# An encoder layer's last projection, its logits and its expert router in another order

## The chip, the cores and the metric

One Trainium2 chip, one core of it. The metric is the device time of one execution of the whole program in microseconds (us). PE is the matrix engine, DVE the vector engine, ACT the scalar engine, POOL the general one, SP the engine that issues most of the DMA transfers.

## What is computed

Two encoder layers over 256 tokens of width 1024, in float32. Each has a mixer of three kinds of attention, gated, summed and multiplied by `w_o`, and then a mixture of 16 SwiGLU experts in 4 groups: the group with the largest logit, and in it the two experts with the largest logits.

```python
def hybrid_mixer(xn, w_in, ...):
    ...
    merged = (jax.nn.sigmoid(ga) * (ya @ w_pa) + jax.nn.sigmoid(gb) * (yb @ w_pb)
              + jax.nn.sigmoid(gc) * (yc @ w_pc))
    return merged @ w_o

def hierarchical_moe(xn, wg, bg, we, be, w1, w3, w2):
    ...
    g_logits = (xf @ wg).astype(jnp.float32) + bg.astype(jnp.float32)
    g_prob = jax.nn.softmax(g_logits, axis=-1)
    g_sel = jnp.argmax(g_logits, axis=-1)
    g_gate = jnp.take_along_axis(g_prob, g_sel[:, None], axis=-1)
    e_logits = ((xf @ we).astype(jnp.float32) + be.astype(jnp.float32)).reshape(N, N_GROUPS, EXPERTS_PER_GROUP)
    e_logits = jnp.take_along_axis(e_logits, g_sel[:, None, None], axis=1)[:, 0]
    top_v, top_i = lax.top_k(e_logits, TOP_K)
    top_w = jax.nn.softmax(top_v, axis=-1) * g_gate
    ...
    for e in range(N_EXPERTS):
        h = jax.nn.silu(xf @ w1[e]) * (xf @ w3[e])
        out = out + combine[:, e:e + 1] * (h @ w2[e])

def reference(...):
    for l in range(DEPTH):
        h = h + hybrid_mixer(rmsnorm(h, norm_mix[l]), ...)
        h = h + hierarchical_moe(rmsnorm(h, norm_ffn[l]), ...)
    return rmsnorm(h, norm_final)
```

## The kernel before

Every engine has its own program, written out by hand; they meet at semaphores. The mixer's programs of all engines follow one list, `TIMELINE`, of steps (a unit of the input projection, a branch product, `m_parts`, `out`, `turn_h`, `logit`), so an engine's order of work is the order of that list and, inside a step, of the code.

Products with weights are done in three passes: a weight piece in `ring` is rounded to `w_hi` by ACT (`split_hi`, L1337), DVE subtracts to get `w_lo` (`split_lo`, L1649), and PE adds hi x hi, hi x lo and lo x hi. A unit or a quarter of `w_o` (256 columns) is split in two halves, each 128x1024. Semaphores `hi_s` and `lo_v` count these halves. In the step of unit n both engines split what unit n + 2 needs; the four quarters of `w_o` follow the last unit (number `N_UNITS - 1`) in the same count. SP waits on `lo_v` before it loads something new over a slot of `ring`, the first ten weight tiles of the experts (2 MB each) among it, and it issues its transfers in a fixed order.

The merged activations are made in four parts. For each of the last four gates PE makes a branch product (L1038), DVE the gated value (L1796) and the sum (L1803), ACT rounds it to `m_hi` (L1507) and DVE subtracts to get `m_lo` (L1690). Quarter n of the output needs all four parts: parts 1 and 2 with the first half of its weights, parts 3 and 4 with the second. Its products with the hi half are L1068, those with `w_lo` L1076: 24 for each of the two token tiles (`tt`), of 256 columns each. DVE adds half of the result to h (L1823; the last quarter by token tile, L1816).

From h, PE turns each quarter (`turn_h`, `turn_last`, L786 for the last), ACT or DVE copies it back (L1521, L1682), and PE makes the 20 logits (`logit`, L775; in the trace each product of these and of the branch products shows as two). ACT and DVE make the root of the mean square beside it. The router is one chain of small DVE operations on `sm` (L1835 to L1875); `chain` lets the next wait for the one before. It ends in `asg`, 1 where a token goes to an expert. PE sums over `asg` to get ranks (L1092 to L1096), DVE adds them to `pos` and makes `sel` for 4 experts, one matrix for each token tile (L1886). PE gathers the tokens with it (`gather`, L1113) and starts the expert pairs (L1168, L1148, L1215). Between logits, ranks and gather PE runs 18 and 4 products with no use for the result (`keep_running`, L792).

## Time and profile before

| | us |
|---|---|
| median of 3 runs | 1104.47 |
| lowest, highest | 1102.85, 1104.99 |
| the profiled execution | 1103.65 |
| its span, first to last instruction | 1101.8 |
| busy: PE, weight loads, DVE, ACT, POOL | 1062.5, 781.7, 543.8, 368.1, 117.7 |
| mean granted clock of PE | 0.996 |
| moved by DMA | 305.79 MB, 278 GB/s over the span |

The times of the table's middle rows come from one profiled execution. A busy PE is one that has a product under way; a product of 256 columns shows as 0.28 us though the next starts 0.12 us later. So work on PE is best read from the starts. The granted clock is 1.0 at 2.4 GHz and 0.5 at 1.2 GHz.

### The profile page before, as it was taken

The page shows a single profiled execution, that of the slowest core. Times are in us where ns is not written, and L with a number is a line of the kernel's source. Part 1 is how long each engine was busy: PE and PEld are TensorE (multiplying, and loading weights), DVE is VectorE, ACT ScalarE, POOL GpSimd, SP SyncE. Part 2 cuts the span into 40 slices and gives each one's busy share as a digit, 9 for nine tenths or more (in the row PEclk, how much of TensorE's full clock was granted, in tenths as well). Part 3 has the DMA queues.
Part 4 walks back from the last instruction along what each step waited for, and adds up shares of the span by engine and source line. Part 5 has one row for each costly group of instructions (what it writes and reads, how often), then busy time and mean ns, then how long its engine had stood idle before and what let it go on. Part 6 is the DMA issues. An engine that isn't in the chain of part 4 may idle for free.

```text
span 1101.8 us, 17770 instructions
## 1 busy us (share of the span) xinstructions
PE 1062.5 (96%) x7173; PEld 781.7 (71%) x7185; DVE 543.8 (49%) x965; ACT 368.1 (33%) x730; POOL 117.7 (11%) x103
## 2 busy tenths in 40 slices
PE   6999999999989999999989999999999999999997
PEld 5988889999974545454569988899999745454543
DVE  4486876444445323233365868764444453232333
ACT  5475654323431111111164655543234311111112
POOL 2232330010010000000012323200100100000000
PEclk9999999999999999999999999999999999999999
DMA  9894433436686999999977543335266869999993
GB/s 308 276 310 153 149 125 110 192 115 255 256 329 281 429 426 428 427 426 427 372 252 243 168 153 129 121 134 191 99 252 254 351 278 429 428 428 426 427 426 115
DMA packets 71106, 305.79 MB, mean 278 GB/s; under 512 B 4272, under 2 KB 22800, under 8 KB 58288
## 3 DMA queue, kind: packets, MB, share of 16 engines
q1 hardware_dynamic: 69568, 302.95, 70.3%
q0 software_dynamic: 880, 0.63, 0.5%
q8 instruction: 59, 0.97, 0.4%
q10 hardware_dynamic: 576, 1.05, 0.3%
q14 instruction: 23, 0.19, 0.0%
HBM read 303.96 MB, written 3.04 MB: 279 GB/s over the span
## 4 chain that ended last, share of the span: by engine, by line
PE 84%; DVE 8%; ACT 4%; issue 3%; DMA 1%; SPq 0%; DVEq 0%; ACTq 0%
PE bank L859 29%; PE bank L1148 11%; PE bank L1215 10%; PE bank L1168 10%; PE bank L1038 6%; PE bank L1113 3%; DVE w_lo L1649 2%; PE bank L1231 2%; ACT w_hi L1337 1%; PE bank L1068 1%; PE bank L1233 1%; DVE sm L1738 1%; PE bank L929 1%; DMA ring<-in_w_in 1%; PE bank L963 1%
## 5 line engine op out<-in xcount | busy, mean ns | idle before, releaser
L1649 DVE TENSOR_TENSOR w_lo<-ring,w_hi 128x1024 fp32r<-128x1024 f32 x148 | 188.4, 1286 | 170.7 <-ACT w_hi L1337 170.4
L859 PE MATMUL bank<-xn_hi,w_hi 128*128 128x256 f32 x832 | 210.3, 290 | 0.5 <-DVE xn_lo L1670 0.5
L1337 ACT ACTIVATE w_hi<-ring 128x1024 fp32r<-128x1024 f32 x148 | 154.7, 1056 | 161.0 <-PE bank L859 142.7
L859 PE MATMUL bank<-xn_lo,w_hi 128*128 128x256 f32 x832 | 204.3, 283 | 0.0
L859 PEld LDWEIGHTS bank<-xn_hi,w_hi 128*128 128x128 f32 x832 | 159.0, 191 | 6.1 <-issue 3.3
L859 PEld LDWEIGHTS bank<-xn_lo,w_hi 128*128 128x128 f32 x832 | 159.2, 191 | 0.2
L859 PE MATMUL bank<-xn_hi,w_lo 128*128 128x256 f32 x832 | 116.8, 283 | 0.6 <-DVE w_lo L1649 0.6
L859 PEld LDWEIGHTS bank<-xn_hi,w_lo 128*128 128x128 f32 x832 | 107.3, 192 | 0.8 <-DVE w_lo L1649 0.8
L1937 DVE SCALAR_TENSOR_TENSOR y_lo<-bank,sm,y_hi 128x512 fp32r<-128x512 f32 x34 | 25.5, 749 | 99.6 <-ACT y_hi L1569 99.6
L1215 PE MATMUL bank<-ring,zone_t 128*64 128x512 f32 x320 | 71.3, 596 | 0.0
L1569 ACT ACTIVATE y_hi<-bank,sm 128x512 fp32r<-128x512 f32 x34 | 23.4, 687 | 104.1 <-PE bank L1215 101.2
L1913 DVE SCALAR_TENSOR_TENSOR zone_t<-bank,sm,zone_t 128x512 f32<-128x512 f32 (+1 forms) x17 | 12.5, 735 | 84.7 <-ACT zone_t L1545 84.7
L1931 DVE SCALAR_TENSOR_TENSOR zone_y<-bank,sm,zone_t 128x256 f32<-128x256 f32 x32 | 21.9, 684 | 62.9 <-PE bank L1148 62.9
L1550 ACT ACTIVATE zone_t<-bank 128x256 f32<-128x256 f32 x16 | 6.1, 383 | 138.5 <-PE bank L1183 138.5
L1215 PEld LDWEIGHTS bank<-ring,zone_t 128*64 128x64 f32 x320 | 21.9, 137 | 40.5 <-issue 40.2
L1468 ACT ACTIVATE zone_p<-bank,sm 128x256 f32<-128x256 f32 x64 | 29.5, 471 | 59.4 <-DVE sm L1744 34.5
L859 PE MATMUL bank<-w_hi,xn_hi 128*128 128x512 f32 (+1 forms) x128 | 47.2, 376 | 1.8 <-ACT zone_b L1437 1.3
L859 PE MATMUL bank<-w_hi,xn_lo 128*128 128x512 f32 (+1 forms) x128 | 45.6, 365 | 0.0
L1038 PE MATMUL bank<-zone_y,ring 128*128 128x256 f32 x192 | 44.1, 379 | 0.0
L1947 DVE TENSOR_TENSOR h<-bank,h 128x512 f32<-128x512 f32 x68 | 42.2, 683 | 2.6 <-PE bank L1233 0.5
L1215 PE MATMUL bank<-early,zone_t 128*64 128x512 f32 x128 | 43.4, 598 | 0.0
L1545 ACT ACTIVATE zone_t<-bank,sm 128x512 f32<-128x512 f32 (+1 forms) x17 | 11.5, 676 | 90.1 <-PE bank L1168 86.5
(295 smaller groups left out, 1853.9 us busy)
## 6 DMA issues: line engine op xcount, KB each, us to landing
ring<-in_w SPq DMA_DIRECT2D x56, 2048.0 KB, 19.4
early<-in_w SPq DMA_DIRECT2D x32, 2048.0 KB, 17.4
ring<-in_w_in SPq DMA_DIRECT2D x31, 2048.0 KB, 8.8
tenth<-in_w SPq DMA_DIRECT2D x11, 2048.0 KB, 16.1
ring<-in_w_o SPq DMA_DIRECT2D x8, 1024.0 KB, 8.4
ring<-in_w_in SPq DMA_DIRECT2D x4, 1024.0 KB, 7.1
ring<-in_w_pa SPq DMA_DIRECT2D x2, 2048.0 KB, 7.9
ring<-in_w_pb SPq DMA_DIRECT2D x2, 2048.0 KB, 8.6
```

Of the source, the lines that this page charges most:

```text
L859: last = pe.matmul(o, lhs, rhs, start=(first and k == ks[0] and w is w_h and x_ is xn_hi3), stop=(done and low == 1 and k == ks[-1]))
L1038: last = pe.matmul(bank[0][:, c2 * T:c2 * T + T], w[:, k, c * P:c * P + P], y_of[br][:, k, :], start=(k == 0), stop=(k == kk - 1))
L1113: last = pe.matmul(bank[banks[step]][:, (c % 2) * T:(c % 2) * T + T], xh_parts[part][:, tt, c * P:c * P + P], sel[tt][:, :], start=(part = ...
L1148: last = pe.matmul(bank[5 + 2 * part][i * CAP:i * CAP + CAP, 0:T], xgT[k // 4][:, k % 4, at:at + CAP], cols, start=(k == 0), stop=(k == KD ...
L1168: last = pe.matmul(o[i * CAP:i * CAP + CAP, :], tokens[:, at:at + CAP], w[i][:, k, :], start=(k == 0), stop=(k == KD - 1))
L1215: last = pe.matmul(bank[6 + dh][i * CAP:i * CAP + CAP, :], hT[:, f, i * CAP:i * CAP + CAP], w[i][:, f, dh * 512:dh * 512 + 512], start=(f ...
L1337: nc.scalar.activation(part_of(w_hi, n, half), weights_of(n, half), ACT.Copy).then_inc(S["hi_s"], 1)
L1468: last = nc.scalar.activation(prob[:, s, tt, :], o[:, tt * T:tt * T + T], ACT.Exp, bias=bias, scale=SCALE, accum_out=acc)
L1569: nc.scalar.activation(y_hi[:, dh * 512:dh * 512 + 512], bank[6 + dh][:, :], ACT.Copy, scale=gate_of).then_inc(S["m_y_s"], 1)
L1649: V.tensor_tensor(part_of(w_lo, n, half), weights_of(n, half), part_of(w_hi, n, half).bitcast(F32), ALU.subtract).then_inc(S["lo_v"], 1)
L1937: V.scalar_tensor_tensor(y_lo[:, dh * 512:dh * 512 + 512], bank[6 + dh][:, :], gate_of, y_hi[:, dh * 512:dh * 512 + 512].bitcast(F32), ALU ...
L1947: V.tensor_tensor(hs, bank[(6 if dh else 2) + tt][:, :], hs, ALU.add).then_inc(S["m_add_v"], 1)
```

## The change

Four things. (1) The first quarter of the output is made by weight halves: both token tiles with the first half, then both with the second; tile 1 goes to bank 7, and DVE adds the tiles to h one by one. DVE makes `w_lo` of the second quarter behind the last part of `m_lo` instead of ahead of the last gated value. (2) Of the logits that stood ahead of the last four products of the last quarter, the second tile's part 2 and part 3 go behind them. (3) In the router, the mask and its addition are one operation, `V.max` gives the eight largest values of each token tile's 16 at once, and the positions of both are found from it; the copy of the counts goes behind the selection. (4) The first gather starts with the first tile's selection and takes the products by token tile.

```diff
+        top8 = e16[3][:, :, 0:8]
...
@@ PE: the first quarter
+                            for half in range(2):
+                                w_h, w_l = part_of(w_hi, u, half), part_of(w_lo, u, half)
+                                pe.wait_ge(S["hi_s"], l * (2 * N_SPLIT) + 2 * u + half + 1)
+                                for tt in range(TT):
+                                    o = bank[7 if tt else 1][:, 0:256]
+                                    for k in range(4 * half, 4 * half + 4):
+                                        if tt == 0 and k % 2 == 0:
+                                            pe.wait_ge(S["m_lo_v"], l * 4 + k // 2 + 1)
+                                        for m in (m_hi3, m_lo3):
+                                            pe.matmul(o, m[:, k, tt * P:tt * P + P], w_h[:, k - 4 * half, :],
+                                                      start=(k == 0 and m is m_hi3), stop=False)
+                                    if tt == 0:
+                                        pe.wait_ge(S["lo_v"], l * (2 * N_SPLIT) + 2 * u + half + 1)
+                                    for k in range(4 * half, 4 * half + 4):
+                                        last = pe.matmul(o, m_hi3[:, k, tt * P:tt * P + P], w_l[:, k - 4 * half, :],
+                                                         start=False, stop=(k == KD - 1))
+                            last.then_inc(S["out_pe"], 1)
+                            continue
@@ PE: the logits
                                 if n == 3 and tt == 1 and half == 1:
-                                    logit(l, 2)
-                                    logit(l, 3, (0,))
+                                    logit(l, 2, (0,))
...
                     elif kind == "turn_h" and n == 3:
+                        logit(l, 2, (1,))
                         turn_last(l, 1)
...
                     elif kind == "logit" and n == 3:
-                        logit(l, 3, (1,))
+                        logit(l, 3)
@@ PE: gather
-                    if step == 0:
-                        pe.wait_ge(S["m_sel_v"], g + l + 1)
-                    if banks[0] != banks[2]:
+                    at_once = banks[0] != banks[2]
+                    if at_once:
                         if step == 0:
                             pe.wait_ge(S["h_lo_p"], l * 5 + 5)
-                    elif step < 2:
+                            pe.wait_ge(S["m_sel_first"], l + 1)
+                    elif step == 0:
+                        pe.wait_ge(S["m_sel_v"], g + l + 1)
...
                     for c in (2 * step, 2 * step + 1):
-                        for part in range(2):
-                            for tt in range(TT):
+                        for tt in range(TT):
+                            if at_once and c == 0 and tt == 1:
+                                pe.wait_ge(S["m_sel_v"], g + l + 1)
+                            for part in range(2):
@@ DVE
                     if kind == "unit":
-                        split_lo(n + 2, l)
+                        if n < N_UNITS - 1:
+                            split_lo(n + 2, l)
                     elif kind == "m_parts":
...
+                        if n == 3:
+                            split_lo(N_UNITS + 1, l)
...
                         dve.wait_ge(S["out_pe"], l * 4 + n + 1)
+                        if n == 0:
+                            for tt in range(TT):
+                                hs = h3[:, tt, 0:256]
+                                last = V.scalar_tensor_tensor(hs, bank[7 if tt else 1][:, 0:256], 0.5, hs, ALU.mult, ALU.add)
+                            last.then_inc(S["h_v"], 1)
+                            continue
@@ DVE: the router
-                V.tensor_tensor(g4a, lg4, col(s2[4], 4), ALU.subtract).then_inc(S["rd_v"], 1)
...
-                chain(V.tensor_tensor(goh, goh, col(s2[5], 4), ALU.is_equal))
-                chain(V.tensor_scalar(goh, goh, -NEG, NEG, ALU.mult, ALU.add))
-                chain(V.tensor_tensor(e16[0].rearrange("p t (g e) -> p t g e", g=N_GRP),
-                                      lg16.rearrange("p t (g e) -> p t g e", g=N_GRP),
-                                      goh.unsqueeze(3).broadcast_to([P, TT, N_GRP, PER_GRP]), ALU.add))
-                def first_max(dst, value, src):
-                    chain(V.tensor_reduce(value, src, AX_X, ALU.max))
+                chain(V.tensor_tensor(goh, goh, col(s2[5], 4), ALU.not_equal))
+                chain(V.scalar_tensor_tensor(e16[0].rearrange("p t (g e) -> p t g e", g=N_GRP),
+                                             goh.unsqueeze(3).broadcast_to([P, TT, N_GRP, PER_GRP]), NEG,
+                                             lg16.rearrange("p t (g e) -> p t g e", g=N_GRP), ALU.mult, ALU.add))
+                V.tensor_tensor(g4a, lg4, col(s2[4], 4), ALU.subtract).then_inc(S["rd_v"], 1)
+                for tt in range(TT):
+                    last = V.max(top8[:, tt, :], e16[0][:, tt, :])
+                chain(last)
+                for nth in range(2):
                     for tt in range(TT):
-                        last = V.scalar_tensor_tensor(dst[:, tt, :], src[:, tt, :], value[:, tt:tt + 1],
+                        last = V.scalar_tensor_tensor(e16[1 + nth][:, tt, :], e16[0][:, tt, :], top8[:, tt, nth:nth + 1],
                                                       cf[:, C_W16:C_W16 + 16], ALU.is_equal, ALU.mult)
-                    chain(last)
-                    chain(V.tensor_reduce(s2[5], dst, AX_X, ALU.max))
-                    chain(V.tensor_tensor(dst, dst, col(s2[5], 16), ALU.is_equal))
-                first_max(e16[1], s2[6], e16[0])
-                chain(V.scalar_tensor_tensor(e16[0], e16[1], NEG, e16[0], ALU.mult, ALU.add))
-                first_max(e16[2], s2[7], e16[0])
+                chain(last)
+                chain(V.tensor_reduce(s2[5], e16[1], AX_X, ALU.max))
+                chain(V.tensor_tensor(e16[1], e16[1], col(s2[5], 16), ALU.is_equal))
+                chain(V.scalar_tensor_tensor(e16[2], e16[1], NEG, e16[2], ALU.mult, ALU.add))
+                chain(V.tensor_reduce(s2[5], e16[2], AX_X, ALU.max))
+                chain(V.tensor_tensor(e16[2], e16[2], col(s2[5], 16), ALU.is_equal))
...
-                V.tensor_copy(cnt, bank[5][:, 32:48]).then_inc(S["pos_v"], 1)
-                dve.wait_ge(S["pos_v"], l + 1)
...
                 select(0)
+                V.tensor_copy(cnt, bank[5][:, 32:48]).then_inc(S["pos_v"], 1)
```

The program for DVE at the end of the mixer, from the third of the four `m_lo` parts, before (L1649 is `w_lo`, L1796 and L1803 the gated value and the sum, L1690 `m_lo`, L1823 the addition to h):

```order
L1690 TENSOR_TENSOR m_lo<-xh,m_hi 128x512
L1649 TENSOR_TENSOR w_lo<-ring,w_hi 128x1024 x2
L1796 SCALAR_TENSOR_TENSOR zone_s<-zone_s,bank 128x512
L1803 TENSOR_TENSOR xh<-xh,zone_s 128x512
L1690 TENSOR_TENSOR m_lo<-xh,m_hi 128x512 x2
L1649 TENSOR_TENSOR w_lo<-ring,w_hi 128x1024 x2
L1823 SCALAR_TENSOR_TENSOR h<-bank,h 128x2x256
```

and after (L1670, L1820, L1827, L1712 and L1849 are the same lines there):

```order
L1712 TENSOR_TENSOR m_lo<-xh,m_hi 128x512
L1820 SCALAR_TENSOR_TENSOR zone_s<-zone_s,bank 128x512
L1827 TENSOR_TENSOR xh<-xh,zone_s 128x512
L1712 TENSOR_TENSOR m_lo<-xh,m_hi 128x512 x2
L1670 TENSOR_TENSOR w_lo<-ring,w_hi 128x1024 x4
L1849 SCALAR_TENSOR_TENSOR h<-bank,h 128x256 x2
```

The two `w_lo` pieces ahead of the gated value have moved behind both `m_lo` parts, where four stand in a row, and the addition is in two.

On PE, at the end of the last quarter, before (L775 and L776 logits, the first two ahead of the `w_lo` products L1076 and L1092, L786 and L787 the turn of tile 1, L792 and L793 `keep_running`):

```order
L775 MATMUL bank<-cur,zone_y 128x20 x4
L775 MATMUL bank<-cur,zone_s 128x20 x2
L1076 MATMUL bank<-w_lo,m_hi 128x256 x4
L786 MATMUL bank<-cf,h 128x128 x2
L775 MATMUL bank<-cur,zone_s 128x20 x2
L792 MATMUL bank<-cb 128x512 x18
```

and after:

```order
L776 MATMUL bank<-cur,zone_y 128x20 x2
L1092 MATMUL bank<-w_lo,m_hi 128x256 x4
L776 MATMUL bank<-cur,zone_y 128x20 x2
L787 MATMUL bank<-cf,h 128x128 x2
L776 MATMUL bank<-cur,zone_s 128x20 x4
L793 MATMUL bank<-cb 128x512 x18
```

Four of the six logit products ahead of the `w_lo` products have moved: two to the place before the turn, two behind it.

## Rows read from the trace of the kernel before

**Rows 1.** The page: chain that ended last, share of the span by engine

```profile
PE 84%; DVE 8%; ACT 4%; issue 3%; DMA 1%; SPq 0%; DVEq 0%; ACTq 0%
```

**Rows 2.** Windows, layer 0's experts: engines' busy us, PE clock, DMA share, GB/s

```profile
331.00:341.00 10.00, 10.00 (x59) 4.42 (x59) 8.98 (x27) 1.54 (x3) 0.00 (x0) 1.00 0.19 39
511.00:531.00 20.00, 19.59 (x122) 9.19 (x120) 6.94 (x16) 1.78 (x4) 0.00 (x0) 1.00 1.01 427
```

**Rows 3.** Timeline, PE, layer 0's first quarter: start, us, line, [idle before]

```profile
283.89 1.89 PE L1038 MATMUL bank<-zone_y,ring 128*128 128x256 f32 x8
...
285.43 0.47 PE L1068 MATMUL bank<-w_hi,m_hi 128*128 128x256 f32 x1
...
289.15 0.36 PE L1068 MATMUL bank<-w_hi,m_hi 128*128 128x256 f32 x1 [1.95 <-DVE m_lo L1690]
...
295.14 0.28 PE L1068 MATMUL bank<-w_hi,m_hi 128*128 128x256 f32 x1
```

**Rows 4.** Timeline, DVE, the same stretch

```profile
285.66 1.23 DVE L1649 TENSOR_TENSOR w_lo<-ring,w_hi 128x1024 fp32r<-128x1024 f32 x1 [2.07 <-ACT w_hi L1337]
286.81 0.68 DVE L1796 SCALAR_TENSOR_TENSOR zone_s<-zone_s,bank 128x512 f32<-128x512 f32 x1
...
288.31 1.36 DVE L1690 TENSOR_TENSOR m_lo<-xh,m_hi 128x512 fp32r<-128x512 f32 x2
```

**Rows 5.** Windows of 2 us, layer 0's first quarter and layer 1's router

```profile
292.00:294.00 2.00, 2.00 (x12) 2.00 (x12) 0.00 (x0) 0.00 (x0) 0.00 (x0) 0.56 1.03 426
872.00:874.00 2.00, 2.00 (x5) 0.66 (x5) 1.63 (x11) 1.05 (x2) 0.46 (x1) 0.50 0.97 410
```

**Rows 6.** Timeline, PE, layer 1: first quarter, its last half, second quarter

```profile
837.73 0.47 PE L1068 MATMUL bank<-w_hi,m_hi 128*128 128x256 f32 x1
...
843.08 0.28 PE L1068 MATMUL bank<-w_hi,m_hi 128*128 128x256 f32 x1
...
845.96 0.28 PE L1068 MATMUL bank<-w_hi,m_hi 128*128 128x256 f32 x1
```

**Rows 7.** Timeline, PE, layer 0: the first logits

```profile
308.56 1.07 PE L775 MATMUL bank<-cur,zone_y 128*128 128x20 f32 x8 [0.88 <-ACT zone_y L1521]
```

**Rows 8.** Timeline, PE, layer 0: the end of the last quarter

```profile
316.37 0.97 PE L775 MATMUL bank<-cur,zone_y 128*128 128x20 f32 x8
...
317.63 0.72 PE L1076 MATMUL bank<-w_lo,m_hi 128*128 128x256 f32 x4
318.87 0.44 PE L786 MATMUL bank<-cf,h 128*128 128x128 f32 x2 [0.52 <-DVE h L1816]
319.82 0.62 PE L775 MATMUL bank<-cur,zone_s 128*128 128x20 f32 x4 [0.52 <-DVE zone_s L1682]
```

**Rows 9.** Timeline, DVE, layer 1: the router

```profile
871.80 0.38 DVE L1835 SCALAR_TENSOR_TENSOR sm<-bank,sm,cur 128x20 f32<-128x20 f32 x2 [0.62 <-PE bank L775]
...
872.41 0.17 DVE L1842 TENSOR_TENSOR sm<-sm 128x8 f32<-128x8 f32 x1
872.50 0.35 DVE L1844 SCALAR_TENSOR_TENSOR sm<-sm,cf 128x4 f32<-128x4 f32 x2
...
874.07 0.38 DVE L1859 SCALAR_TENSOR_TENSOR sm<-sm,cf 128x16 f32<-128x16 f32 x2
874.49 0.19 DVE L1862 TENSOR_REDUCE sm<-sm 128x2 f32<-128x32 f32 x1
...
877.24 0.17 DVE L1875 COPY sm<-bank 128x16 f32<-128x16 f32 x1
877.45 0.76 DVE L1886 TENSOR_TENSOR sel<-cf,sm 128x256 fp32r<-128x256 f32 x2
```

**Rows 10.** Timeline, PE, layers 0 and 1: the products that keep it running

```profile
320.50 3.83 PE L792 MATMUL bank<-cb 128*128 128x512 bf16 x17
...
871.90 4.90 PE L792 MATMUL bank<-cb 128*128 128x512 bf16 x17 [0.22 <-issue]
```

**Rows 11.** The shuffle's line: ns min/median/max, first and last start us

```profile
L1710 DVE STREAM_SHUFFLE zone_c<-zone_s x10: 725/741/753, 66.5 to 699.0; 128x512 f32<-128x512 f32 x10
```

More of the change, by code:

```diff
@@ L436, in build @@
             lam_v lam_pe lam_s gains_pe gain1_v final_v
-            sq part_s std_s xh_v turned x_hi_s x_lo_v sq2 ss_v rstd_v h_hi_s h_lo_p m_rs m_rs_s turned_h turned_first hT_in_s hT_in_v
+            sq part_s std_s xh_v turned x_hi_s x_lo_v sq2 ss_v rstd_v h_hi_s h_lo_p m_sel_first m_rs m_rs_s turned_h turned_first hT_in_s hT_in_v
             hi_s lo_v v_pe half_pe unit_pe unit_s swap_v cos_p sin_p rope_v vstep bias_p
@@ L1063, in _ @@
                                 for k in range(4 * half, 4 * half + 4):
-                                    if n == 0 and tt == 0 and k % 2 == 0:
-                                        pe.wait_ge(S["m_lo_v"], l * 4 + k // 2 + 1)
                                     for m in (m_hi3, m_lo3):
@@ L1099, in gather @@
                 def gather(g, step, banks=(0, 1, 0, 1)):
-                    if step == 0:
-                        pe.wait_ge(S["m_sel_v"], g + l + 1)
-                    if banks[0] != banks[2]:
+                    at_once = banks[0] != banks[2]
+                    if at_once:
                         if step == 0:
                             pe.wait_ge(S["h_lo_p"], l * 5 + 5)
-                    elif step < 2:
+                            pe.wait_ge(S["m_sel_first"], l + 1)
+                    elif step == 0:
+                        pe.wait_ge(S["m_sel_v"], g + l + 1)
+                    if not at_once and step < 2:
                         pe.wait_ge(S["m_xgT_v"], g * 4)
-                    else:
+                    elif not at_once:
                         pe.wait_ge(S["m_xgT_v"], g * 4 + step - 1)
                     for c in (2 * step, 2 * step + 1):
-                        for part in range(2):
-                            for tt in range(TT):
+                        for tt in range(TT):
+                            if at_once and c == 0 and tt == 1:
+                                pe.wait_ge(S["m_sel_v"], g + l + 1)
+                            for part in range(2):
                                 last = pe.matmul(bank[banks[step]][:, (c % 2) * T:(c % 2) * T + T],
@@ L1868, in _ @@
+                chain(V.tensor_reduce(s2[5], e16[1], AX_X, ALU.max))
[3 more added lines that the diff above has]
+                chain(V.tensor_tensor(e16[2], e16[2], col(s2[5], 16), ALU.is_equal))
                 V.tensor_tensor(asg, e16[1], e16[2], ALU.add).then_inc(S["asg_v"], 1)
                 dve.wait_ge(S["asg_v"], l + 1)
-                V.tensor_tensor(s2[2], s2[7], s2[6], ALU.subtract).then_inc(S["rd_v"], 1)
+                V.tensor_tensor(s2[2], top8[:, :, 1], top8[:, :, 0], ALU.subtract).then_inc(S["rd_v"], 1)
@@ L1888, in select @@
                                                bc(pos[:, tt, e0:e0 + 4].unsqueeze(2), [P, 4, CAP]), ALU.is_equal)
+                        if tt == 0 and e0 == 0:
+                            last.then_inc(S["m_sel_first"], 1)
                     last.then_inc(S["m_sel_v"], 1)
@@ L1989, in _ @@
                 V.tensor_copy(of_row[:, :, N_EXP + 1], cf[:, C_TOK:C_TOK + TT]).then_inc(S["of_row_v"], 1)
+                dve.wait_ge(S["pos_v"], l + 1)
                 thr = cf[:, C_THR:C_THR + N_THR]
```

## The prediction, made before the changed kernel was run

> **What bounds the kernel now.** I read the page first: the span is 1101.8 us, and the chain that ended last is matrix work for 84% of it, with 8% on DVE [rows 1]. Then the stretches of the expert stage. There PE is busy throughout, and so is the DMA: 427 GB/s from 341 us on. Which of them sets the pace? PE is busy in all of the ten us from 331 on and in 19.6 of the 20 us from 511 on, and the chain of waits names no transfer there. Between 331 and 341 us the DMA moves only 39 GB/s [rows 2]: its ten prefetched tiles have landed, and the next is released by the first expert products. So the stream of weights starts again when PE gets there. It is no fixed point in time, and whatever brings PE to the experts earlier moves the whole stage. What the change can win is therefore the shift of the first expert product in each of the two layers, and it is won twice.
>
> The change touches the way to that point at three places: the first quarter of the product with w_o, the logits behind the last quarter, and the router on DVE. I read each by its timeline in layer 0 or 1 (one operation follows another there), and the other layer beside it.
>
> **Place 1, the first output quarter.** Before, PE starts it at 285.43, runs the 12 products of token tile 0 with the first half of the weights, and idles 1.95 us until 289.15, when DVE has written the third part of m_lo [rows 3]. DVE is late because it first makes w_lo for the *next* quarter: it waits for its w_hi until 285.66 and starts the last gated sum (L1796) at 286.81, while PE's branch product, for which that sum is meant, ended at 283.89 + 1.89 = 285.78. The two m_lo parts follow from 288.31 [rows 4]. In layer 1 the same picture: quarter 0 from 837.73 to 845.96, 8.23 us [rows 6]. In layer 0 it lasts from 285.43 to 295.14, 9.71 us [rows 3], since from 290 to 294 us the granted clock is near one half, 1.2 GHz (0.56 in the row, with the products behind the idle 1.95 us) [rows 5].
>
> After, PE has 24 products with the first half of the weights, of both token tiles, ahead of the first that needs m_lo part 3. At full clock 24 take 845.96 - 843.08 = 2.88 us, 0.12 each [rows 6]; with 0.19 for the start (the first product after a change of operand, by the two layers' first eight) PE asks for part 3 at 285.43 + 3.07 = 288.50 and for part 4 at 288.98. DVE, with the w_lo pieces behind m_lo, can start the sum at about 285.83, 0.98 earlier, so its m_lo parts run from 287.33 and 288.01 and end at 288.0 and 288.7. No wait is left, by a margin of 0.3 us. The quarter is then 48 x 0.12 + 0.19 = 5.95 us. Saved: layer 1, 8.23 - 5.95 = **2.28 us**; layer 0, 9.71 - 5.95 = **3.76 us**, of which 1.5 is the clock, if it stays full with the idle time gone.
>
> What the move costs: w_lo of quarter 1 (two pieces of 1.23 us [rows 4]) now ends at about 291.1, and PE, starting quarter 1 at 291.4, wants its first half at 292.5 and its second at 294: hidden, by over 1 us. SyncE waits for the second of these pieces before it refills that slot with an expert tile, behind which three more loads stand. It is released some 4 us later than now, but the queue then still holds about 5 MB (w_o quarter 3 and two tiles), 12 us at 427 GB/s, so the stream has no hole, and these tiles are wanted 30 us later. The addition to h of quarter 0 is now two of 128x256. The wide one is like L1796, 0.68 [rows 4]; a pair of 128x256 takes 0.76 in the selections [rows 9]. I take + 0.1. It counts, because ScalarE's squares, w_hi and the copy for the first logits hang on it, and PE waits 0.88 us for that copy before its first logits [rows 7]. Net: 3.66 and 2.18 us.
>
> **Place 2, the logits.** Ahead of the last four products of the last quarter stand the logits of part 2 for both token tiles and of part 3 for tile 0: three equal pieces from 316.37 to 317.63, 0.42 each. After those four, PE idles 0.52 us for the addition to h, and 0.52 us more for DVE's copy of the turned tile [rows 8]. After the change only one piece, part 2 of tile 0, stands ahead of them. The other two go into the two idle times of 0.52, one into each, which cover them by 0.1. All that hangs on the last four products, the roots on ScalarE too, comes 2 x 0.42 = **0.84 us** earlier. If the cover were too short, what sticks out would be at most 0.1 a layer.
>
> **Place 3, the router.** From the first logit sum (871.80) to the first selection (877.45) it is 5.65 us of small DVE steps in layer 1, nearly each waiting for the one before [rows 9]. Such a dependent step is 877.45 - 877.24 = 0.21 us; a pair of independent scalar_tensor_tensor and its link is 874.49 - 874.07 = 0.42, also 0.21 each; the independent subtraction g4a costs 0.09 (872.41 to 872.50) and costs that in its new place too. Gone: the tensor_scalar folded into its successor, two maxima by tensor_reduce, and the copy of the counts ahead of the selection: 4 x 0.21 = 0.84. That copy goes to where DVE waits for the gather (over 1 us idle), and its reader, the list of overfull experts, comes later. New: two MAX, one for each token tile. No row shows a MAX. The nearest is a tensor_reduce over 32 columns, one such small step, 0.21; a cheapest price is 0.09, that of the independent subtraction, and a dear one 0.74, that of L1710, a shuffle of 128x512 [rows 11]. I take 0.21, since it reads 16 columns: 0.42 for the pair (0.18 to 1.5). Net **0.42 us** a layer.
>
> The Trainium skill describes MAX8 in "Vector Engine (DVE) Microarchitecture Reference", section "The match/index hardware and the swap-based sort pattern", as a streaming sort with one pass over the elements. With the fixed 75 ns and 1.04 ns a column of the section "Measured stream behaviour on trn2", my estimate by that page is 0.1 us for each MAX, and the net by it 0.62 instead of 0.42 us a layer. No run here shows it yet.
>
> The gather: before, PE starts when both selections stand. After, it may run two products with the first tile's selection while DVE, 0.35 us, makes the second: 2 x 0.12 = **0.24 us**. Place 3 gives 0.66 us a layer.
>
> **Sum.** Layer 0: 3.66 + 0.84 + 0.66 = 5.16. Layer 1: 2.18 + 0.84 + 0.66 = 3.68. One thing comes off: in layer 1 the granted clock is 0.50 from 872 to 874 us [rows 5], so the 18 products that keep PE running last 4.90 us from 871.90, where layer 0 needs 3.83 [rows 10], and already hold up the ranks by about 0.2 us. If that stays, the 0.21 us won before the ranks is lost there. 8.84 - 0.21 = **8.6 us**. The profiled execution took 1103.65 us for its span of 1101.8; minus 8.6 that is 1095.0. The median of the three runs, 1104.47, stands 0.8 higher, so 1095.8 us.
>
> **The rivals.**
> - *The clock of the router in layer 1 recovers as well.* For: PE's two idle times before it shrink from 0.52 to 0.1 us. Against: what fills them are small products, and layer 0 had the same idle time and no fall. Worth 0.43 us at the logits, 0.15 at the ranks and the 0.21: gain 9.4, **1095.0 us**.
> - *The fall of the clock moves instead of going.* The same 1.95 us of idle time brought it down in layer 0 and not in layer 1, so idle time alone does not decide; a new one behind the logits of layer 0, or one that stays at the output, costs 0.6 to 1.5 us: gain about 7.2, **1097.3 us**. The Trainium skill ("TensorE: Matmul & The Clock Gate", "Part 1: The HAM clock gate") says that the gate's watching runs free of the kernel's own timing; the difference between the layers agrees.
> - *DVE does not get ahead.* If the sum started at 286.81 as now, PE would ask for part 4 at 288.98 and get it at 289.7: 0.7 us lost a layer. Against it stands the end of the branch product, 285.78. Gain 7.3, **1097.2 us**.
> - *Slower.* MAX is a slow program. Place: twice on the router's chain in each layer. Four of them must lose 8.6 us, so the sign turns where one costs 0.21 + 8.6/4 = 2.4 us, three times the shuffle of 512 columns, for 16; at 3 us each the kernel takes **1107 us**. Only that the operation is unseen speaks for it.
>
> **How the numbers follow.** Forecast 0.42; clock of the router recovers too 0.28; the clock falls elsewhere 0.17; DVE not ahead 0.08; a shortfall below 5 us that I can't name 0.03; slower 0.02. The range takes in the first four, the prices of MAX (0.5 us down, 2.2 up, though the top is far from 16 columns) and 1 us of scatter of a median (the three runs span 2.1 us): 1093.9 to 1098.4. A measurement here tells about 0.2%, 2.2 us, from no change. All named gains are over 7 us, so faster 0.96, same 0.02, slower 0.02.
>
> **What would show it.** PE without idle time in quarter 0, which lasts 5.95 us in both layers; DVE's last gated sum right behind the branch product; a granted clock of 1.0 at the output of layer 0; the last four products directly behind 0.4 us of logits; from the first logit sum to the first selection 5.2 us; two gather products ahead of the second selection. The forecast is wrong if PE waits for w_lo in quarter 1, if a MAX is over 0.5 us, or if the expert stage begins to wait for its tiles.

## The result and the profile after

| | before | after |
|---|---|---|
| median, us | 1104.73 (1102.85 to 1105.46, 4 runs) | 1093.17 (1092.44 to 1093.92, 4 runs) |
| profiled execution, us | 1103.65 | 1093.38 |
| span, us | 1101.8 | 1091.5 |
| mean granted clock | 0.996 | 0.998 |

The ratio is 0.9898, with a 95% interval of 0.9881 to 0.9915. The medians differ by 11.6 us (9.4 to 13.1 by the interval), where 8.6 were forecast, and the median lies 0.7 us below the range given. The direction and the places were right; the amount was not.

The page of the changed kernel, its span, PE's share and the chain that ended last:

```profile
span 1091.5 us, 17766 instructions
...
PE 1058.3 (97%) x7173; PEld 779.2 (71%) x7185; DVE 543.4 (50%) x965; ACT 368.3 (34%) x730; POOL 117.8 (11%) x103
...
PE 84%; DVE 7%; ACT 4%; issue 3%; DMA 1%; DVEq 0%; SPq 0%; ACTq 0%
```

DVE has 7% of the chain where it had 8% [rows 1]. The stretches of the experts, shifted by what layer 0 won, against [rows 2] (us, PE, weight loads, DVE, ACT, POOL, then clock, DMA share, GB/s):

```profile
321.30:331.30 10.00, 10.00 (x62) 5.87 (x63) 7.70 (x24) 0.00 (x0) 0.00 (x0) 1.00 0.37 157
505.00:525.00 20.00, 19.60 (x122) 9.30 (x120) 6.97 (x16) 1.83 (x4) 0.00 (x0) 1.00 1.00 426
```

PE stays full and the stream at 426 GB/s: the expert stage did not notice. From the first expert product of layer 0 to layer 1's first output quarter it is 506.51 us before and after. So each layer's gain is read between the start of its first output quarter and its first expert product.

**Place 1.** PE in layer 0, against [rows 3]:

```profile
283.52 1.89 PE L1039 MATMUL bank<-zone_y,ring 128*128 128x256 f32 x8
285.06 0.47 PE L1056 MATMUL bank<-w_hi,m_hi 128*128 128x256 f32 x1
...
288.12 0.28 PE L1056 MATMUL bank<-w_hi,m_hi 128*128 128x256 f32 x1
...
291.00 0.28 PE L1085 MATMUL bank<-w_hi,m_hi 128*128 128x256 f32 x1
```

No row carries idle time, and the quarter lasts 291.00 - 285.06 = 5.94 us (5.95 forecast, 9.71 before). In layer 1 it is 5.94 too (8.23 before). DVE in the same stretch, against [rows 4]:

```profile
285.45 0.69 DVE L1820 SCALAR_TENSOR_TENSOR zone_s<-zone_s,bank 128x512 f32<-128x512 f32 x1 [4.41 <-PE bank L1039]
286.24 0.69 DVE L1827 TENSOR_TENSOR xh<-xh,zone_s 128x512 f32<-128x512 f32 x1
286.97 1.36 DVE L1712 TENSOR_TENSOR m_lo<-xh,m_hi 128x512 fp32r<-128x512 f32 x2
288.24 2.35 DVE L1670 TENSOR_TENSOR w_lo<-ring,w_hi 128x1024 fp32r<-128x1024 f32 x2
```

The sum now waits for the branch product alone and starts 0.39 us after the first product of the quarter (1.38 before); both `m_lo` parts stand at 286.97 + 1.36 = 288.33, and PE, 0.48 us behind the start of its second half, asks for the fourth at 288.60. The clock at the output and in layer 1's router, against [rows 5]:

```profile
292.00:294.00 2.00, 2.00 (x19) 2.00 (x18) 1.65 (x2) 1.27 (x2) 0.00 (x0) 1.00 0.95 393
...
862.00:864.00 2.00, 1.94 (x10) 0.92 (x12) 1.63 (x9) 1.67 (x2) 0.85 (x1) 1.00 0.79 319
864.00:866.00 2.00, 2.00 (x10) 0.69 (x7) 1.71 (x12) 0.21 (x1) 0.00 (x0) 1.00 1.02 434
```

Both stand at 2.4 GHz, where they stood at 1.2.

**Place 2.** PE at the end of layer 0's last quarter, against [rows 8]:

```profile
312.31 0.52 PE L776 MATMUL bank<-cur,zone_y 128*128 128x20 f32 x4
312.67 0.72 PE L1092 MATMUL bank<-w_lo,m_hi 128*128 128x256 f32 x4
313.23 0.52 PE L776 MATMUL bank<-cur,zone_y 128*128 128x20 f32 x4
313.91 0.44 PE L787 MATMUL bank<-cf,h 128*128 128x128 f32 x2 [0.16 <-DVE h L1840]
314.19 0.52 PE L776 MATMUL bank<-cur,zone_s 128*128 128x20 f32 x4
314.86 0.62 PE L776 MATMUL bank<-cur,zone_s 128*128 128x20 f32 x4 [0.16 <-DVE zone_s L1703]
```

One piece of logits stands ahead of the four products, the others fill the two idle times down to 0.16. They do not reach across, so nothing sticks out. The whole row of logits and turns, from 316.37 to 320.50 before and from 312.31 to 315.55 after, is 0.89 us shorter. From the first logits to the first logit sum: 12.00 us before, 11.10 after.

**Place 3.** DVE in layer 1's router, against [rows 9]:

```profile
862.84 0.62 DVE L1873 SCALAR_TENSOR_TENSOR sm<-sm,cf 128x4 f32<-128x4 f32 x2
...
864.20 0.25 DVE L1885 MAX8 sm<-sm 128x8 f32<-128x16 f32 x2
864.57 0.67 DVE L1889 SCALAR_TENSOR_TENSOR sm<-sm,cf 128x16 f32<-128x16 f32 x4
865.28 0.19 DVE L1892 TENSOR_REDUCE sm<-sm 128x2 f32<-128x32 f32 x1
```

Two MAX8 are 0.25 us busy. The stages of both layers, each a difference of two starts of the timelines (us):

| from, to | before, layers 0 / 1 | after | saved | forecast |
|---|---|---|---|---|
| first quarter, second quarter | 9.71 / 8.23 | 5.94 / 5.94 | 3.77 / 2.29 | 3.76 / 2.28 |
| second quarter, first logits | 13.42 / 13.41 | 13.50 / 13.50 | -0.08 / -0.09 | -0.1 |
| first logits, first logit sum | 12.00 / 12.43 | 11.10 / 11.11 | 0.90 / 1.32 | 0.84 |
| logit sum, first selection | 5.82 / 5.65 | 4.96 / 5.04 | 0.86 / 0.61 | 0.42, less 0.21 in layer 1 |
| selection, first expert product | 4.84 / 4.83 | 4.60 / 4.60 | 0.24 / 0.23 | 0.24 |
| all | 45.79 / 44.55 | 40.10 / 40.19 | 5.69 / 4.36 | 5.16 / 3.47 |

Another 0.37 us lies ahead of layer 0's first quarter (285.43 and 285.06), in which the change touches nothing. Three traces of the kernel before have this start at 285.43, 285.30 and 284.77, and all 14 traces of this case at 284.48 to 286.01; no run shows what moves it. 5.69 + 4.36 + 0.37 = 10.4 us, and the spans differ by 10.3.

Two questions stay. Why is the router better than forecast? And why does the median gain 11.6 where the profiled executions differ by 10.3?

### The profile page after: what moved, and what is told of

The parts are those of the page before. It is cut to its first block, busy times and chain, and to the rows that moved or that the text cites. A ratio compares the mean times of both kernels' runs of the same rounds, so it can differ in the third digit from the quotient of the medians.

```text
span 1091.5 us, 17766 instructions
## 1 busy us (share of the span) xinstructions
PE 1058.3 (97%) x7173; PEld 779.2 (71%) x7185; DVE 543.4 (50%) x965; ACT 368.3 (34%) x730; POOL 117.8 (11%) x103
## 4 chain that ended last, share of the span: by engine, by line
PE 84%; DVE 7%; ACT 4%; issue 3%; DMA 1%; DVEq 0%; SPq 0%; ACTq 0%
PE bank L860 29%; PE bank L1169 11%; PE bank L1236 10%; PE bank L1189 10%; PE bank L1039 6%; PE bank L1134 3%; DVE w_lo L1670 2%; PE bank L1252 2%; PE bank L1254 1%; ACT w_hi L1358 1%; DVE sm L1762 1%; PE bank L930 1%; DMA ring<-in_w_in 1%; PE bank L964 1%; PE bank L1085 1%
## 5 line engine op out<-in xcount | busy, mean ns | idle before, releaser
L1670 DVE TENSOR_TENSOR w_lo<-ring,w_hi 128x1024 fp32r<-128x1024 f32 x148 | 188.5, 1288 | 155.8 <-ACT w_hi L1358 155.5
```

What stands on the lines that cost most here:

```text
L1670: V.tensor_tensor(part_of(w_lo, n, half), weights_of(n, half), part_of(w_hi, n, half).bitcast(F32), ALU.subtract).then_inc(S["lo_v"], 1)
```

## The experiments

All times are beside runs of the kernel before on the same chip: median 1104.46 us for e1 to e4, 1104.06 for e5 to e8, 1104.28 for e9 and e10.

### Place 1, taken apart

**e1_dve_order**: the kernel before with only the order of DVE's work changed.

```diff
-                        split_lo(n + 2, l)
+                        if n < N_UNITS - 1:
+                            split_lo(n + 2, l)
...
+                        if n == 3:
+                            split_lo(N_UNITS + 1, l)
```

> The kernel before, with only DVE's order changed: w_lo of output quarter 1 behind the last m_lo part. Theory of the prediction: DVE's last gated value starts at 285.8 instead of 286.8 and m_lo part 3 stands at 287.7 instead of 289.0, so PE's idle time of 1.95 us in the first quarter falls to about 0.65 in each layer: 2 x 1.3 = 2.6 us faster, 4.1 if the clock fall of layer 0's first quarter goes with it. Rival (PE's order alone makes the gain, DVE is held by something else): under 0.5 us.

Measured: 1100.42 us (ratio 0.9960, 0.9947 to 0.9973). The first quarter lasts 7.25 us in both layers, with 0.97 of idle time: 0.98 less than the 8.23 of a quarter at full clock, the amount by which the prediction moved the sum. The 1.3 us a layer and the 0.65 of idle time expected of this run were wrong. The median gains 4.0 us, 2.1 more than the two waits.

**e2_halves**: only the first quarter by weight halves, with the addition to h in two (the first and the sixth piece of the diff above).

> The kernel before, with only the first quarter by weight halves (PE's order, and the addition to h in two), DVE's w_lo still ahead of the gated value. Theory: 1.44 of the 1.95 us of idle time is filled with tile 1's first half, 0.5 stays; 2 x 1.44 - 2 x 0.1 = 2.7 us faster, 4.2 with the clock of layer 0. Rival (the DVE order alone suffices): the same 2.7 here and in the run with DVE's order alone, and no more for both together.

Measured: 1099.46 us (0.9958, 0.9945 to 0.9971); 6.79 us in both layers with 0.51 of idle time, so 1.44 saved. Less 0.08 for the addition to h, that is 2.7 us of waits in both layers; the median gains 5.0. In the trace the clock is full at both outputs and falls in both routers.

**e4_place1**: both together, all else as before.

> The kernel before, with both parts of place 1 (DVE's order and the first quarter by halves). Theory: the quarter takes 5.95 us in both layers, 3.66 + 2.18 = 5.8 us faster than a before with the clock fall in layer 0's output, 4.4 than one without. Rival (part of the gain of the whole change came from the clock at other places): more than 5.8, or far less with the 11.3 of the whole then unexplained.

Measured: 1097.58 us (0.9938, 0.9925 to 0.9951; 1097.34 to 1098.08 in five runs); 5.94 us in both layers. The two halves save 0.98 + 1.44 = 2.42, together 2.29: with either alone some idle time is left, and the pair ends in work. By its waits place 1 is worth 2 x (2.29 - 0.08) = 4.4 us. The median gained 6.9 (5.5 to 8.3 by the interval, which also holds the 5.8 expected with one fall). The other 2.5 us are no wait. In the trace the clock is full at both outputs, but it falls in layer 0's router:

```profile
318.00:320.00 2.00, 2.00 (x7) 0.61 (x5) 1.53 (x10) 0.49 (x2) 0.00 (x0) 0.50 1.00 426
```

### How much of it is the clock

**e3_filler**: the kernel before, its wait untouched; 8 products with no use for the result are put into the idle 1.95 us.

```diff
+                                    if n == 0 and tt == 0 and k == 4:
+                                        keep_running(bank[4], 8)
```

> The kernel before, with 8 products without use (128x512, bank 4) in PE's idle time of the first quarter, ahead of the wait for m_lo part 3; the wait itself stays. It tells the clock apart from the wait. If the idle time brings the clock down: no fall at the output in any execution, and the kernel is up to 1.5 us faster on the mean of its executions, with a smaller spread than before's 2.6 us. If the idle time has nothing to do with it: same time, same falls. If the filler itself delays PE (8 x 0.213 = 1.7 us of 1.95): nothing lost.

Measured: 1101.66 us (0.9980, 0.9971 to 0.9989). Of 12 runs 9 took 1101.3 to 1101.95 us. The spread did not shrink as expected: it is 3.8 us, and 4.0 in the 17 runs beside it. The trace is of one of the three others (1103.69). PE's timeline in layer 0:

```profile
286.86 1.90 PE L792 MATMUL bank<-cb 128*128 128x512 bf16 x8
...
319.03 5.29 PE L792 MATMUL bank<-cb 128*128 128x512 bf16 x12
```

and two of its windows, the output of layer 0 and its router:

```profile
290.00:292.00 2.00, 2.00 (x19) 2.00 (x18) 0.00 (x0) 0.26 (x2) 0.00 (x0) 1.00 0.93 360
...
320.00:322.00 2.00, 2.00 (x7) 0.63 (x5) 1.73 (x11) 0.56 (x2) 0.00 (x0) 0.50 0.99 418
```

The output is at 2.4 GHz and its quarter lasts 8.23 us in both layers, where layer 0 took 9.71. By itself this trace is no proof, as the unchanged kernel can have 8.23 there too (e12 below); the median of the 12 runs, 2.8 us lower with every wait in place, is the stronger sign. In this execution the clock fell in both routers: in layer 0, 12 of the products that keep PE running last 5.29 us and the selection comes 7.13 us behind the logit sum, not 5.82.

**e9_fillers**: e3, with two such products at each of the two idle times of 0.52 us too, both at the end of the last quarter; none stands ahead of the first logits.

```diff
+                        keep_running(bank[4], 2)
                         turn_last(l, 1)
...
+                        keep_running(bank[4], 2)
                         logit(l, 3, (1,))
```

> The kernel before, with every wait of the change's places left as it is, and fillers alone added to the idle time of TensorE: 8 in the first output quarter's idle time, two ahead of the last output quarter and two ahead of the dense products behind the first logits. The theory (a part of the gain comes from clock falls that follow TensorE's idle time, in some executions in one place and in some in another) expects the waits unchanged (first quarter 8.23 us in both layers, first logits to first logit sum 12.0 to 12.4, logit sum to selection 5.65 to 5.82, then 4.84), a granted clock of 0.998 and, by the 9 of 12 runs of e3_filler in which the clock did not fall, 1101.3 to 1101.9 us in nearly every run, so a median of 1101.5. The rival (the fillers of e3_filler had already taken what there is, and its three longer runs come from something that TensorE's idle time does not set) expects the same share of longer runs as there, one in four at 1103.7 to 1105.1 with a clock of 0.994, and a median near 1101.7 to 1102.

Measured: 1102.15 us (0.9982, 0.9973 to 0.9991). In the profiled execution (1101.05 us) all waits are as before and no stage shows a fall: 8.24 and 8.21, then 12.00 in both layers. These rows give the length of a layer's way without any fall, from the first output quarter to the first expert product:

```profile
284.48 0.47 PE L1070 MATMUL bank<-w_hi,m_hi 128*128 128x256 f32 x1
...
328.81 3.65 PE L1172 MATMUL bank<-ring,zone_p 128*64 128x512 f32 x16
```

That is 44.33 us; layer 1 has 44.32. The changed kernel's 40.10 and 40.19 are 8.4 us less in both layers together: the change without any clock. But 5 of 11 runs took 1102.65 to 1103.48, four of them at a clock of 0.997 and one at 0.999. My expectation of 1101.5 in nearly every run was wrong: the clock of four of them says that fillers don't hold it in every execution, and the fifth has another cause that I don't know. None of the five was traced.

**e10_without_place1**: the changed kernel with place 1 undone.

> The changed kernel with place 1 alone undone: first output quarter in whole rows, with the order of VectorE's work as it was. Waits alone would give back 2.28 us in each layer (8.23 against 5.94 us from the first quarter's start to the second's): 1093.2 + 4.6 = 1097.8 us. The theory that the clock's fall goes with the idle time expects up to 1.5 us more for each layer in which the clock falls there: 1097.8 where it falls in none, 1099.3 in one, 1100.8 in both, a median near 1098.5 to 1099.5 and a clock below the changed kernel's 0.998. The rival (the clock's share of the gain belonged to the router) expects 1097.8 and 0.998 in nearly every run.

Measured: 1099.53 us (0.9956, 0.9942 to 0.9969; 1098.22 to 1100.23 in five runs). Undoing it costs 6.4 us, again about 2 more than the 4.4 of the waits. What shortens or fills the 1.95 us gains more than its waits each time, by the medians: 2.1 us in e1, 2.3 in e2, 2.8 in e3, 2.5 in e4, 1.9 here. Windows of the profiled execution (1100.13 us), the output of layer 0 and that of layer 1:

```profile
290.00:292.00 2.00, 2.00 (x11) 2.00 (x10) 0.00 (x0) 0.00 (x0) 0.00 (x0) 0.50 0.92 393
...
840.00:842.00 2.00, 2.00 (x11) 2.00 (x11) 0.00 (x0) 0.00 (x0) 0.00 (x0) 0.50 0.96 410
```

Here both layers fall to 1.2 GHz: the quarters last 9.72 and 9.73 us. The first trace of the kernel before had shown one such fall; an execution can have two. The other runs can have fewer: three of the five are at a mean clock of 0.997, where this one has 0.995, and took 1098.22 to 1099.53. The rival, which put the clock's share down to the router, falls with this.

**e11_before_look** and **e12_before_look2**: the unchanged kernel before, for two more traces of it.

> The kernel before once more, unchanged, for the trace of another execution of it. The theory (its usual execution has more clock falls than the profiled one of 1103.65 us, since TensorE's idle time of 1.95 us in an output quarter can bring one in either layer) expects a first output quarter of 9.7 us in layer 1 as well, where the first trace has 8.23, or a fall in another stretch behind idle time, a clock of 0.993 to 0.995 and a time of 1104.3 to 1105.5 us. The rival (the longer runs of the kernel before are made of something else than these falls) expects 8.23 us in layer 1 and the time to go with no stretch of half clock.

> The same kernel again, a third trace of it. As for e11_before_look: if the time is 1103.5 us or less, one of the two stretches (first output quarter in either layer, 1.5 us each, or the router) should be without a fall; at 1104.5 us or more all falls should be there, each as 1.5 us in the length of its stretch.

Measured: 1103.58 and 1103.21 us; neither is as long as the median of 1104.3, so the usual execution was not caught, and the second fall at an output that e11 was to show was not there. e11 repeats the first trace (9.72 us in layer 0, 8.23 in layer 1, and the router of layer 1 at 0.50). In e12 the output of layer 0 keeps its clock; windows of layer 0's output and router, then of layer 1's output and router:

```profile
290.00:292.00 2.00, 2.00 (x19) 2.00 (x18) 0.00 (x0) 0.00 (x0) 0.00 (x0) 1.00 1.08 459
...
318.00:320.00 2.00, 2.00 (x8) 1.12 (x8) 1.23 (x8) 1.97 (x4) 0.84 (x1) 0.50 0.79 319
...
840.00:842.00 2.00, 2.00 (x11) 2.00 (x11) 0.01 (x1) 0.78 (x2) 0.00 (x0) 0.50 1.19 466
...
872.00:874.00 2.00, 2.00 (x6) 0.68 (x5) 1.62 (x10) 0.50 (x2) 0.00 (x0) 0.50 0.95 401
```

So the three traces have seven falls in six layers: three at an output (9.71, 9.72, 9.64 us instead of 8.23) and four in a router, and layer 1 of e12 has both. What one costs is best read over the whole way from the first output quarter to the first expert product: 44.33 us without a fall (e9), 44.5 to 44.6 with one in the router, 45.8 with one at the output, 46.0 with both. A fall at the output costs 1.5 us, one in the router 0.2 to 0.3. An execution of the kernel before with a fall at both outputs and none in a router would take, from the profiled one, 1103.65 + 1.5 - 0.2 = 1104.9 us. That is also the median of its 24 runs at a mean clock of 0.993, among the 56 beside the experiments; the 24 runs at 0.995 or more, to which the profiled one belongs, have 1103.6. That the usual long execution is this one is worked out from e10 and these traces, not seen. Nor does the mean clock alone tell the time: e12 has 0.994 and is the shortest of the three, since its first quarter starts 0.66 us earlier than the first trace's.

One trace cannot say what a fall depends on. All 14 traces, two layers each, can be counted, by whether the clock is near 0.5 in a window of 2 us:

| | layers | with a fall |
|---|---|---|
| at the output, the 1.95 us of idle time as before (before, e5, e6, e10, e11, e12) | 12 | 7 |
| at the output, idle time shorter, filled or gone (the others) | 16 | 0 |
| in the router, the logits as before (before, e1 to e4, e6, e11, e12) | 16 | 9 |
| in the router, the logits moved or fillers there (after, e5, e7 to e10) | 12 | 0 |

So each of the two falls goes with PE's idle time just ahead of its own place. In the counted traces of e1 and e6 the router has no fall though the logits stand as before, so the idle time there allows a fall and does not force one.

### Places 2 and 3

**e5_logits**: the kernel before with place 2 alone.

```diff
-                                    logit(l, 2)
-                                    logit(l, 3, (0,))
+                                    logit(l, 2, (0,))
...
+                        logit(l, 2, (1,))
                         turn_last(l, 1)
...
-                        logit(l, 3, (1,))
+                        logit(l, 3)
```

> The kernel before, with only the logits moved (place 2). Theory: from the first logits to the first logit sum 12.00 falls to 11.1 us in each layer, 2 x 0.84 to 0.9 = 1.7 to 1.8 us faster; where PE's idle times of 0.52 us brought the clock down in the router, as in layer 1 of the profiled execution, up to 0.6 us more for each. Rival (the roots on ScalarE, 0.2 us behind PE, take over): under 1 us.

Measured: 1101.68 us (0.9979, 0.9970 to 0.9989), 2.4 us by the medians; 11.11 us from logits to logit sum in both layers, with idle times of 0.16. No router has a fall in this trace, while the output of layer 0 still has its own (9.71 us). One such trace alone would not show that moving the logits does it, as e6 below has none either; the count above speaks for it.

**e6_router**: the kernel before with the router on DVE alone, without the earlier gather.

> The kernel before, with only DVE's router and the moved copy of the counts (place 3 without the gather). Theory by the trace of the changed kernel: from the first logit sum to the first selection 5.82 and 5.65 fall to 5.0 us, 1.3 to 1.5 us faster in all. By the step of the prediction (MAX at 0.21): 0.84. Rival (PE's 18 keep-running products become the bound, since a shorter router reaches them while the clock is low): 0.5 or less, and the ranks start behind a row of these products.

Measured: 1103.5 us (0.9991, 0.9982 to 1.0). That is 0.6 us by the medians, where 1.3 to 1.5 were expected; the interval, 0 to 2.0 us, holds both. In the trace: 4.96 us in both layers (5.82 and 5.65 before), and 4.84 behind it. No router has a fall there, though the logits were left as they are:

```profile
870.00:872.00 2.00, 1.94 (x12) 1.05 (x13) 1.51 (x8) 1.96 (x3) 0.84 (x1) 1.00 0.70 287
```

But the trace is of one of the three short runs (1100.15 to 1101.66 us). The other nine took 1103.11 to 1104.21, and whether there the rival held, with the ranks behind PE's products at a low clock, is not shown.

**e7_max_more**: the changed kernel with six more MAX in each router, whose results nobody reads.

```diff
+                for at_ in range(6):
+                    V.max(exist[:, 8 * at_:8 * at_ + 8], e16[0][:, at_ % 2, :])
```

> The changed kernel, with six more MAX in each router, ahead of the two and into columns that nobody reads. Price of one MAX: with 0.21 us as predicted, 2 x 6 x 0.21 = 2.5 us slower than the changed kernel; with 0.08 to 0.12 as its trace shows for a pair (0.29 with the link), 1.0 to 1.4 us slower.

Measured: 1095.15 us (0.9917, 0.9903 to 0.9931), 2.0 above the changed kernel. DVE in layer 1:

```profile
866.08 0.56 DVE L1885 MAX8 sm<-sm 128x8 f32<-128x16 f32 x6
866.55 0.24 DVE L1887 MAX8 sm<-sm 128x8 f32<-128x16 f32 x2
```

Six take 866.55 - 866.08 = 0.47 us from start to start: **0.08 us** for one, if nothing depends on it. The router grows by 0.46 and 0.64 us, 1.1 in all. The 2.0 us between the medians are more than the 1.0 to 1.4 expected at that price; in the profiled executions the other 0.95 lies ahead of layer 0's first quarter (286.01 and 285.06), where the two kernels are the same.

### What is left: the first logits

**e8_logit0_later**: the changed kernel, with the logits of part 1 moved behind the next part's turn, out of the wait for ACT's copy (0.88 in [rows 7], 0.95 now).

```diff
+                                logit(l, 0)
...
-                    elif kind == "logit" and n == 0:
-                        logit(l, 0)
```

> The changed kernel, with the logits of part 0 moved from behind the turn of quarter 1 to behind the turn of quarter 2, where their input has long been copied. The changed kernel's PE still waits 0.95 us for that copy in each layer. Theory: both waits go, 2 x 0.95 = 1.9 us faster than the changed kernel, about 1091.3 us. Rival (ScalarE's or DVE's chain ends next, so that PE waits later for the same thing): under 1 us, with a new wait ahead of the turn of quarter 2 or 3.

Measured: 1091.49 us (0.9885, 0.9871 to 0.9900; 1090.68 to 1091.71 in four runs), the best of all, 1.7 us below the changed kernel. The first logits stand without idle time ahead of them:

```profile
306.99 0.60 PE L765 MATMUL bank<-cf,h 128*128 128x128 f32 x4
307.42 0.97 PE L776 MATMUL bank<-cur,zone_y 128*128 128x20 f32 x8
308.24 0.36 PE L1086 MATMUL bank<-w_hi,m_hi 128*128 128x256 f32 x1
```

The changed kernel at the same logits:

```profile
302.95 0.60 PE L765 MATMUL bank<-cf,h 128*128 128x128 f32 x4
304.50 1.07 PE L776 MATMUL bank<-cur,zone_y 128*128 128x20 f32 x8 [0.95 <-ACT zone_y L1542]
305.41 0.36 PE L1085 MATMUL bank<-w_hi,m_hi 128*128 128x256 f32 x1
```

The stretch from the first quarter to the experts is 1.2 us shorter in each layer than in the changed kernel, more than the wait of 0.95. From the turn to the logits it is 1.55 us there and 0.43 here, 1.12 less, and from the logits to the next product 0.91 and 0.82. The idle time is counted from the end of the turn's products, and products that follow one another overlap by part of their 0.60 us; a wait loses that overlap too.

## Why the prediction was right in part, and where it failed

- **Place 1: right.** 5.94 us for 5.95, DVE 0.99 us earlier for 0.98, the pair of additions 0.08 for 0.1, no wait for `w_lo`, and the clock back at the output of layer 0. The rival "DVE does not get ahead" fell.
- **Place 2: right.** 0.90 for 0.84. A piece of logits is not a third of 1.26 us: the one left ahead of the four products takes 312.67 - 312.31 = 0.36, so 0.90 goes, and a piece covers 0.36 of the 0.52, which leaves the 0.16.
- **Place 3, the router: mis-sized.** The failed term is the net of 0.42 us a layer; measured were 0.86 and 0.61 (e6 alone: 0.86 and 0.69). The before value of layer 1, 5.65, comes from a router with a fall; with the clock full there the stretch takes 5.82 to 5.85 in both layers of e1, e5 and e9, so like for like the change gains 0.8 to 0.9 a layer. From the first maximum to `asg` I expected no gain, since two MAX at 0.21 were to eat the two reductions; measured there were 2.52 - 2.12 = 0.40 us in layer 0 and 2.40 - 2.20 = 0.20 in layer 1. The MAX pair with its link is 317.87 - 317.58 = 0.29 in layer 0 and 0.37 in layer 1 instead of 0.42. I had priced an independent operation by a dependent one, though the independent subtraction at 0.09 stood in the same rows, and I had named it as the cheap end. And the four scalar_tensor_tensor in a row cost 0.70 (317.87 to 318.57), not 2 x 0.42, since they share one link: a saving that I had left out. The estimate by the Trainium skill ("Vector Engine (DVE) Microarchitecture Reference", "Measured stream behaviour on trn2"), 0.1 us for each MAX, agrees better with the 0.08 measured than my 0.21 did; at 0.1 the net is 0.84 - 0.20 = 0.64, not the 0.62 written. The rest are pauses of DVE of about 0.3 us for which the trace shows no releaser: L1873 lasts 0.62 us in both layers after, its counterpart L1844 0.34 and 0.35 before, while L1842 has the pause in layer 0 before, and layer 1 before has none. What makes them stays open.
- **The gather: right**, 0.24.
- **The 0.21 that was to come off in layer 1: wrong.** It assumed that the router's clock stays low. The first rival came true: the clock is at 1.0 there, and the stretch from the logits to their sum gained 1.32 instead of 0.84. That place 2 does that is borne out by the count (9 falls in 16 layers without it, none in 10 with it), not by the single trace of e5.
- **The step to the median: wrong, and the largest miss.** I took the 0.8 us between the profiled execution and the median as a constant, to be added after the change too. It goes with the clock: the runs of the kernel before at 0.993 have a median 1.3 us above those at 0.995 or more, and the profiled execution has 0.996. After the change the median is 0.2 us *below* the profiled execution: 1.0 us of the miss of 2.6, though four runs fix a median no better than that. The rest, read against the way without a fall (e9), is 0.8 for the router in both layers, 0.1 for the logits, 0.4 for the clock (1.7 us in the first trace, where I had 1.5 - 0.21), and most of the 0.37 ahead of the quarter, which is scatter.
- **The second rival, the fall of the clock moves: seen elsewhere, not here.** In e2, e3 and e4, which keep the clock at the output, the fall is in layer 0's router, where the first trace had none; so it is in e12, the unchanged kernel. In the changed kernel all idle times on the way shrank together, and its trace shows no fall from the first output quarter to the experts in either layer. I gave 1.5 us of clock to one layer of one execution, where e4 and e10 give 2 to 2.5 us to place 1 in the median.

In the median, then: 4.4 us of waits at place 1, 1.8 at place 2, 1.7 in the router, 0.5 at the gather make 8.4, all four as e9's layers give them; the clock and scatter give about 3 of the 11.6. The split of these 3 between the places and executions is bounded by e3, e4, e9 and e10, not shown exactly.

## What to carry to other kernels

Short idle times of PE on a path that is otherwise full cost more than their length: read the granted clock behind each, in both layers or repetitions, and ask what the median executions do that the profiled one does not. A difference between a profiled execution and the median is not a constant to be carried over, if the change removes what may cause it. And price an added operation by whether something waits for it (here 0.21 to 0.23 us on DVE) or it only stands in a row (0.08 to 0.17).

## What was not expected of the hardware

In the kernel before, idle times of 1.95 and twice 0.52 us in an otherwise full PE go with falls to 1.2 GHz of which the place changes from one execution to the next of the same program: three traces, six layers, seven falls, at two places. Over all traces there are 7 falls in 12 layers at the output with its 1.95 us, and none in 16 where that time is shorter, filled or gone. Products without use in it took 2.8 us off the median with every wait in place, yet not in every execution the fall elsewhere (e3, e9). A MAX8 over 16 columns costs 0.08 us in a row. And a wait of 0.95 us cost PE 1.2, as the products around it no longer overlapped (e8).
